# A decoder layer's second FFN product: tokens on the partitions, 256 weight columns moving, and no transposes behind it

**Trace summary.** One profiled execution on the slowest core, in us unless ns is written; L12 is line 12 of the kernel. 1 busy time (PEld: TensorE's weight loads), 2 busy tenths in 40 slices (PEclk: granted clock), 3 DMA queues, 4 the chain that ended last, 5 costly groups with the idle time before them and its releaser, 6 DMA issues.

```text
span 2545.4 us, 48143 instructions; the slowest of 8 cores (2538.7 to 2545.4 us)
## 1 busy us (share of the span) xinstructions
PE 2258.3 (89%) x14394; PEld 1235.6 (49%) x14394; DVE 1553.5 (61%) x3070; ACT 1419.3 (56%) x3166; POOL 1241.5 (49%) x1202
## 2 busy tenths in 40 slices
PE   3665499999989999999989998999989998999797
PEld 1334244555455554555455554555455554555343
DVE  1444346785568656785568566775678566764371
ACT  1442236773477546774477547763577547753461
POOL 2145214673257524673267435672267435673372
PEclk7875699899989999899989999999989998999899
DMA  9999999924613344324613344234613353234232
GB/s 170 157 175 111 171 166 191 184 96 145 209 67 143 122 151 159 112 102 154 207 65 139 112 171 160 100 117 133 210 64 132 126 183 134 100 109 151 98 134 90
DMA packets 81079, 351.27 MB, mean 138 GB/s; under 512 B 7187, under 2 KB 12476, under 8 KB 62780
## 3 DMA queue, kind: packets, MB, share of 16 engines
q1 hardware_dynamic: 55436, 300.44, 34.8%
q0 software_dynamic: 25392, 47.75, 15.4%
HBM read 379.11 MB, written 48.26 MB: 168 GB/s over the span
## 4 chain that ended last, share of the span: by engine, by line
PE 66%; DVE 13%; issue 8%; ACT 5%; DMA 4%; POOL 3%; another core or an unknown queue 0%; DVEq 0%; ACTq 0%; POOLq 0%; SPq 0%
PE ps L962 32%; PE ps L1220 11%; PE ps L1196 4%; DVE rN L1638 3%; PE ps L1169 2%; PE ps L1183 2%; PE ps L1104 2%; DMA rH<-ada_w 2%; PE ps L1114 2%; PE ps L1118 2%; PE ps L952 1%; DVE rF L1813 1%; DVE rF L1808 1%; PE ps L944 1%; PE ps L1080 1%
## 5 line engine op out<-in xcount | busy, mean ns | idle before, releaser
L962 PE MATMUL ps<-uT,wr 128*128 128x512 bf16 x4928 | 1126.5, 380 | 16.9 <-DVE rF L1813 11.4
L962 PEld LDWEIGHTS ps<-uT,wr 128*128 128x128 bf16 x4928 | 470.3, 98 | 541.7 <-issue 32.6
L1220 PE MATMUL ps<-rH,wr 128*128 128x512 bf16 x1408 | 319.1, 379 | 1.0 <-POOL rH L2016 1.0
L2024 POOL TENSOR_TENSOR rF<-rF 128x511 f32<-128x511 f32 x176 | 223.3, 1269 | 123.7 <-DVE rF L1816 89.1
L1638 DVE SCALAR_TENSOR_TENSOR rN<-ps,vec,rN 128x509 f32<-128x509 f32 (+2 forms) x288 | 213.8, 747 | 70.7 <-ACT hdn L1351 50.1
L2016 POOL TENSOR_TENSOR rH<-rF 128x512 bf16<-128x512 f32 x176 | 223.7, 1271 | 32.4 <-ACT rF L1488 25.8
L1220 PEld LDWEIGHTS ps<-rH,wr 128*128 128x128 bf16 x1408 | 135.2, 98 | 148.3 <-issue 2.2
L1419 ACT ACTIVATE rN<-ps 128x512 bf16<-128x512 f32 x160 | 93.8, 601 | 199.6 <-PE ps L1114 194.1
L2003 POOL TENSOR_TENSOR por<-por,half 128x1 f32<-128x1 f32 x64 | 35.1, 549 | 308.3 <-DVE por L1791 308.0
L1747 DVE TENSOR_TENSOR rN<-ps,mk 128x512 bf16<-128x512 f32 x192 | 127.7, 685 | 84.6 <-PE ps L1104 83.8
L2010 POOL TENSOR_TENSOR xh<-xh,rH 128x1024 f32<-128x1024 f32 x64 | 150.6, 2359 | 29.7 <-DVE rH L1800 29.7
(11 more groups left out here) (225 smaller groups left out, 4026.8 us busy)
## 6 DMA issues: line engine op xcount, KB each, us to landing
wr<-wsc_up SPq DMA_DIRECT2D x88, 1024.0 KB, 4.9
wr<-wsc_dn SPq DMA_DIRECT2D x64, 704.0 KB, 4.3
wr<-wsc_ma SPq DMA_DIRECT2D x32, 768.0 KB, 4.5
wr<-wsc_md SPq DMA_DIRECT2D x32, 768.0 KB, 6.6
xnb<-x SPq DMA_DIRECT2D x32, 512.0 KB, 6.5
xh<-x SPq DMA_DIRECT2D x32, 512.0 KB, 9.0
wr<-wsc_wo SPq DMA_DIRECT2D x16, 1024.0 KB, 6.1
out<-xh SPq DMA_DIRECT2D x32, 512.0 KB, 5.1
```

What stands on the lines that cost most here:

```text
L962: i = mm(out=p, lhsT=wu[:, kc, c0:c0 + 128], rhs=uT[t % 2][:, kc, :], start=kc == 0, stop=kc == KC - 1)
L1220: i = mm(out=p, lhsT=wd[:, f, (oc % 2) * 128:(oc % 2) * 128 + 128], rhs=hidT[:, fc, :], start=fc == 0, stop=fc == NPAIR - 1)
L2024: tt(out=acc, in0=acc, in1=fft[pr % 2][:, 1:T], op=ALU.add).then_inc(*G_up.up("v"))
```

**Old kernel.**

- time, median of 3 runs (lowest, highest): 2557.55 us (2557.46, 2567.7)
- the profiled execution's own time; its span: 2546.97 us; 2545.4 us
- spans of the 8 cores: 2538.7 to 2545.4 us
- mean granted TensorE clock of the cores: 0.924 to 0.930
- busy: TensorE, its weight loads: 2258.3 us (89%), 1235.6 us (49%)
- busy: VectorE, ScalarE, GpSimd: 1553.5 us (61%), 1419.3 us (56%), 1241.5 us (49%)
- chain that ended last, by engine: PE 66%, DVE 13%, issue 8%, ACT 5%, DMA 4%, POOL 3%

**Task.**

```python
def conv_ffn(h, w_up, conv_w, w_down):          # h (b, s, 1024), w_down (2816, 1024)
    u = causal_depthwise_conv(h @ w_up, conv_w)
    gate, val = jnp.split(u, 2, axis=-1)
    return (jax.nn.gelu(gate, approximate=True) * val) @ w_down

...
    h = h + g1 * rms_norm(hybrid_mixer(...), norm_mix_post)
    u = rms_norm(h, norm_ffn_pre) * (1.0 + sc2) + sh2
    y = conv_ffn(u, ffn_w_up, ffn_conv_w, ffn_w_down)
    h = h + g2 * rms_norm(y, norm_ffn_post)
```

**Modification.** The step `dw` takes hidT as the stationary operand, 128 features by 128 tokens, and 256 columns of `w_down` as the moving one. Step number oc makes the output columns from 256 * (oc // 2) on, of token blocks 0 and 1 (even oc) or 2 and 3 (odd oc): both blocks share one bank, 256 columns each. The copies write y2k, tokens on the partitions, where y2T was. The step `y2`, its four places in TensorE's list and its banks are gone; the squares and the scaling read y2k in SBUF. Waits that stood on `y2` now stand on the copies or on the last reading of y2k, and one wait is written out that had been implied (`cvP` for the recurrence's last transposes).

```diff
-y2.0@4=299.599742 y2.1@6=302.830514 y2.2@4=308.714371 y2.3@6=310.350193      (TensorE's list)
...
-        y2T = v3(at_byte(rF, 0, 4096, F32), KC, T)
+        y2k = v3(at_byte(rF, 0, 4096, F32), NB, D)
...
                 for f in range(11):
                     fc = 11 * hf + f
                     w.wait_ge(*G_hid.at("h", t * NPAIR + fc))
-                    i = mm(out=p, lhsT=wd[:, f, (oc % 2) * 128:(oc % 2) * 128 + 128], rhs=hidT[:, fc, :], start=fc == 0, stop=fc == NPAIR - 1)
+                    for b in range(2):
+                        i = mm(out=p[:, 256 * b:256 * b + 256], lhsT=hidT[:, fc, blk(2 * (oc % 2) + b)], rhs=wd[:, f, :], start=fc == 0 and b == 0, stop=fc == NPAIR - 1 and b == 1)
                 i.then_inc(*P_dw.up("ab"[hf]))
 
-            def y2(t, b):
-                p = take2(BANK["y2", t, b], V_po.at("y", PO_NO["p2", t, b]))
-                w.wait_ge(*A_yd.at("y", t * 4 + 3))
-                w.wait_ge(*V_yd.at("y", t * 4 + 3))
-                for oc in range(8):
-                    i = pe.transpose(out=p[:, blk(oc)], in_=y2T[:, oc, blk(b)], identity=ident)
-                i.then_inc(*P_y2.up("t"))
...
                     if t:
                         w.wait_ge(*P_pn.at("t", 8 * t - 1))
-                        w.wait_ge(*P_y2.at("t", t * NB - 1))
+                        w.wait_ge(*V_po.at("y", max(PO_NO["p2", t - 1, i] for i in range(NB))))
...
                         w.wait_ge(*V_dn[j].at("st", ((t - 1) * NB + 2 + j) // 2))
+                        w.wait_ge(*P_dn[j].at("yt", ((t - 1) * NB + 2 + j) // 2))
...
                 else:
-                    w.wait_ge(*P_y2.at("t", t * NB + b))
+                    w.wait_ge(*(A_yd if b < 2 else V_yd).at("y", t * 4 + 3))
...
-                fn(out=jk, in_=ps2(BANK["wo" if kind == "pw" else "y2", t, b]), func=AF.Square, accum_out=po_ss[n % 2][:, :]).then_inc(*A_sq.up("q"))
+                fn(out=jk, in_=ps2(BANK["wo", t, b]) if kind == "pw" else y2k[:, b, :], func=AF.Square, accum_out=po_ss[n % 2][:, :]).then_inc(*A_sq.up("q"))
...
-                    fn(out=y2T[:, oc, :], in_=ps[BANK["dw", t, oc, 0]], func=AF.Copy).then_inc(*A_yd.up("y"))
+                    fn(out=y2k[:, 0:2, 128 * oc:128 * oc + 256], in_=v3(ps[BANK["dw", t, oc, 0]], 2, 256), func=AF.Copy).then_inc(*A_yd.up("y"))
...
-                stt(out=yt[n % 2], in0=ps2(BANK["wo" if kind == "pw" else "y2", t, b]), scalar=r[:, 0:1], in1=(g2w if kind == "p2" else g1w)[:, :],
+                stt(out=yt[n % 2], in0=ps2(BANK["wo", t, b]) if kind == "pw" else y2k[:, b, :], scalar=r[:, 0:1], in1=(g2w if kind == "p2" else g1w)[:, :],
                     op0=ALU.mult, op1=ALU.mult).then_inc(*V_po.up("y"))
...
-                    cp(out=y2T[:, oc, :], in_=ps[BANK["dw", t, oc, 0]]).then_inc(*V_yd.up("y"))
+                    cp(out=y2k[:, 2:4, 128 * oc - 128:128 * oc + 128], in_=v3(ps[BANK["dw", t, oc, 0]], 2, 256)).then_inc(*V_yd.up("y"))
```

More of the change, by code:

```diff
@@ L351 @@
 dw.2.0@7=251.903226 dw.2.1=252.318845 dw.3.0@6=257.939366 dw.3.1=260.071482 dw.4.0@5=266.126664 dw.4.1=271.226862 dw.5.0@7=277.914626
-dw.5.1=279.952242 dw.6.0@5=286.380309 dw.6.1=290.310691 dw.7.0@6=293.69987 dw.7.1=295.11333 y2.0@4=299.599742 y2.1@6=302.830514 y2.2@4=308.714371
-y2.3@6=310.350193
+dw.5.1=279.952242 dw.6.0@5=286.380309 dw.6.1=290.310691 dw.7.0@6=293.69987 dw.7.1=295.11333
     """,
@@ L832, in build_program @@
         P_md, A_md, V_md, G_md = sig("p_md", "b", "g"), sig("a_md", "s"), sig("v_md", "m"), sig("g_md", "m")
-        P_wo, P_y2 = sig("p_wo", "h0", "h1"), sig("p_y2", "t")
+        P_wo = sig("p_wo", "h0", "h1")
         V_pv, V_po, G_pr, G_po = sig("v_pv", "v"), sig("v_po", "y"), sig("g_pr", "r"), sig("g_po", "x")
@@ L1219, in dw @@
                     w.wait_ge(*G_hid.at("h", t * NPAIR + fc))
-                    i = mm(out=p, lhsT=wd[:, f, (oc % 2) * 128:(oc % 2) * 128 + 128], rhs=hidT[:, fc, :], start=fc == 0, stop=fc == NPAIR - 1)
+                    for b in range(2):
+                        i = mm(out=p[:, 256 * b:256 * b + 256], lhsT=hidT[:, fc, blk(2 * (oc % 2) + b)], rhs=wd[:, f, :], start=fc == 0 and b == 0, stop=fc == NPAIR - 1 and b == 1)
                 i.then_inc(*P_dw.up("ab"[hf]))
-            def y2(t, b):
-                p = take2(BANK["y2", t, b], V_po.at("y", PO_NO["p2", t, b]))
-                w.wait_ge(*A_yd.at("y", t * 4 + 3))
-                w.wait_ge(*V_yd.at("y", t * 4 + 3))
-                for oc in range(8):
-                    i = pe.transpose(out=p[:, blk(oc)], in_=y2T[:, oc, blk(b)], identity=ident)
-                i.then_inc(*P_y2.up("t"))
             steps = {"ada": ada, "e8": e8, "bias": bias_, "gw": gw, "xT": xT, "pnT": pnT, "q": q, "k": k_, "v": v_, "cvP": cvP, "cvN": cvN, "z": z, "at": at, "dn": dn,
-                     "ma": ma, "md": md, "wo": wo, "up": up, "dw": dw, "y2": y2}
+                     "ma": ma, "md": md, "wo": wo, "up": up, "dw": dw}
             for kind, *a in ORDER["PE"]:
```

**Predicted.** The prediction took TensorE to bound the kernel where the change acts. Transposes and their waits 34 us, plus 1.5 at the end, minus 6 for new waits, gave about 30 of 2,557 us: 2,528 us, range 2,505 to 2,552.

**Outcome.** Run time went up by 1.0%.

The changed kernel is slower: 2584.83 us (median) against 2555.95 us for the kernel before; the ratio is 1.0102, 95% interval 1.0087 to 1.0117. Measured again on another occasion it gave 1.0096 (1.0081 to 1.0111). Medians are of all executions of a kernel, while ratios leave out those that fell in the chip's slower state, which any kernel meets now and then, so a ratio can differ a little from the quotient of two medians.

The account below looks back on a forecast made before the run.

Parts of the forecast that it names:

- I put 0 us on the product: Second FFN product: 2,816 matmuls of 256 columns replace 1,408 of 512, weight loads double but hide; 0 us.
- 34 us of TensorE's order, all of it on the path: Behind the second FFN product: removing 256 float32 transposes saves 28 us plus 5.5 us of waits, all on the path.
- I take off 6 us for new waits: Where ScalarE and VectorE are the busier engines: unshrunk vector work turns part of the gain into waits, 6 us lost.
- Squares and scaling from SBUF, about the same durations, off the path: Squares and scaling behind the FFN: reading SBUF rather than PSUM keeps about the same durations, off the path.
- 1 to 2 us at the last tile's end: Last tile's end: first two token blocks can be squared while the last product runs, gaining 1 to 2 us.
- The clock as the way to a slower end: One more clock drop in each of eight tiles after faster products: 52 us come back, giving 2,580 us.
- 7% for slower: Whole kernel: chance 0.07 of slower by over 0.5%, against 0.8 for faster by over 0.5% and 0.13 within 0.5%.

**Why the prediction was wrong.**

**What happened.** The kernel got about 24 us slower (ratio 1.0096 to 1.0102). The main cause is the scaling behind the FFN, a VectorE instruction with a factor from SBUF. It now reads its other operand from SBUF too, and then makes no headway while a GpSimd instruction that reads SBUF runs: it takes 2,109 ns on average in place of 1,279, and 3.23 us where it meets GpSimd's residual add. Behind it in VectorE's list stands the recurrence's step that frees PSUM bank 0, and in TensorE's list the fourth gate projection (ma.3) needs that bank. TensorE idles 4.1 us there in each of the seven tiles that have a next tile, and behind that the granted clock falls from its upper level (2.4 GHz) to its lower one (1.2 GHz) for 3.4 us. A tile's period is the time from one tile's second FFN product to the next one's. In the middle tiles its account closes: 3.5 us of transposes are gone, the product costs 0.4 us, TensorE's idle time grows by 5.12 - 0.33 = 4.8 us and the lower clock costs 1.7 us, 3.4 us in all, and the period went from 283.35 to 286.72 us.

Two runs show the cause. With GpSimd's add cut to 16 columns (most of the FFN's result left out) and nothing else changed, the scaling that meets the add took 1.28 us from SBUF, TensorE's wait was 2.2 us at most, the clock stayed up, and the seven periods took 22.2 us less than in the changed kernel. With the new product and the full add, but squares and scaling read from PSUM behind one transpose of eight, the scaling took 1.28 us, the wait was 1.8 us at most, the clock stayed up too, and the kernel took 0.9977 of the time before.

**"I put 0 us on the product."** Nearly right. The 128x128 weight loads (98 ns each) do hide behind 256 columns: matmuls with a load each started 109 ns apart, busy time went from 319.1 to 322.6 us, and with the product alone changed, all transposes kept, the seven periods grew by 3.7 us and the kernel took 1.0009 of the time (interval 0.9991 to 1.0027).

**"34 us of TensorE's order, all of it on the path."** This step failed, although TensorE was busy in all 15 us of that stretch. With 7/8 of the transposes taken out and the scaling still fast, 3.1 us less work for TensorE per tile shortened the period by 1.3 us: ma.3's second half moved from 67.7 to 67.0 us in the tile, and TensorE waited out the rest. TensorE's work ended there together with another chain, the recurrence's over VectorE and GpSimd, tied to TensorE by the bank that both use. The wait didn't show before because the transposes filled it. With ma.3 moved to banks that the transposes had given up, and GpSimd's add cut to 16 columns, the period was 284.27 - 281.07 = 3.2 us shorter than with the new product alone, near the 4 x 0.88 = 3.5 us that the transposes had taken. How much of that the bank gives with GpSimd's add in full was not measured.

**"I take off 6 us for new waits."** Far too small, and placed elsewhere, in the stretches where ScalarE and VectorE are busier than TensorE. The new waits came right behind the product: 4.8 us a tile, some 34 us in seven tiles, with 1.7 us a tile more by the clock.

**"Squares and scaling from SBUF, about the same durations, off the path."** This is the step that turned the sign: it gave the scaling no extra time, without a reason from a row. The squares on ScalarE did stay about the same (1,053 ns against 1,021). The scaling went from 1,279 to 2,109 ns, and it was on the path through VectorE's fixed order. The trace before had part of what was needed: GpSimd's add ran at the same time as this scaling in every tile, and the scaling's factor already came from SBUF. What the overlap costs with two operands from SBUF, no row of that trace shows. The Trainium skill, "SBUF — State Buffer", section "Who interferes with whom", states that a VectorE instruction with two SBUF inputs contends with a GpSimd instruction that reads SBUF, over a port pair that is an exclusive lock, and that the order of issue decides who blocks; outside the modes that use both ports, one with at most one SBUF input doesn't contend. The traces agree on all three: the scalings that came second end 1.08 us after GpSimd's instruction, GpSimd's add took 3.33 us in place of 2.36 when it came second, and with PSUM as the source the same overlap cost nothing (1.28 us).

**"1 to 2 us at the last tile's end."** The forecast gain at the end of the kernel was a small loss: from the last product's last matmul to the end the changed kernel took 21.2 us against 20.8. The first two squares did run ahead of the last copy, but three of the four last scalings took 2.85 to 3.21 us, each held by the add of the block before.

**The clock as the way to a slower end.** The drop came, but it was neither the start of the loss nor its larger part. The prediction gave it 52 us over eight stretches; it came in every middle tile, for 3.4 us, and cost about 1.7 us there (ma.3 took 4.27 us from its start to the next step's, 2.59 us at the full clock). It followed the 4.1 us of idle time: with waits of 2.2 us at most it was gone, and with ma.3's banks exchanged and waits of 2.4 to 2.5 us it came in 14 of 40 middle tiles.

**The range and the chances.** The measured time lies above the range of 2,505 to 2,552 us, and 7% for slower rested on the clock alone. A list of each instruction whose operands move from PSUM to SBUF, with what GpSimd does at that time, would have named the stronger rival, with a bound on its price from the rows: at most GpSimd's 2.36 us added to a scaling of 1.28 us, where 3.23 us were measured.

**What to carry to other kernels.**

When a change moves an operand from PSUM to SBUF, count the SBUF inputs of every VectorE instruction that reads it, and look at what GpSimd runs beside it: here the second SBUF input turned 1.28 us into up to 3.23 us. TensorE's busy share of 100% in a stretch does not say that its time is worth its length; take out work in thought and ask which bank, held by whom, the next step would wait for. Where a change gives up banks, hand them to the steps that share theirs with another chain: two digits of the bank list made the changed kernel 18 us faster (14 us of them in its tiles).

**What the runs showed of the hardware.**

- A scaling on VectorE (scalar_tensor_tensor, 128x1024 float32) with two SBUF operands that starts while a GpSimd instruction on SBUF runs ends 1.08 or 1.09 us after that one's end, in all 184 such pairs of the changed kernel's eight cores, whether GpSimd's instruction is an add of 1,024 float32 columns or a product of 512; GpSimd's add that came second took 3.33 us in place of 2.36.
- A 16-column add of GpSimd, 0.22 us alone, took 1.20 us when it came while such a VectorE instruction was running.
- With one operand from PSUM and one from SBUF the same VectorE instruction took 1.28 us beside the same GpSimd instructions.
- An idle stretch of 4.1 us of TensorE, ahead of which it had been busy at the full clock, was followed by 3.4 us at the lower level in all 40 middle tiles; one of 2.2 us at the same place (GpSimd's add cut to 16 columns) in none; and one of 2.4 to 2.5 us (ma.3's banks exchanged) in 14 of 40.
- The time before the first FFN product differed by 8 us between two measurements of the same program (567.3 and 559.5 us), the tiles by less than 0.1 us in the mean period.
